# Attention values in natural orientation with pairwise transposes, in a hybrid decoder block

**Trace summary.** The page is one execution under the profiler, slowest core; times in us unless marked ns, Lnnn a source line. Parts: engine busy times, 40 slices in busy tenths (PEclk is TensorE's granted clock), DMA queues, the critical chain, the costliest instruction groups (busy, mean ns, idle before and its releaser), DMA issues.

```text
span 1746.4 us, 26316 instructions
## 1 busy us (share of the span) xinstructions
PE 1575.2 (90%) x8638; PEld 1274.5 (73%) x8638; DVE 1071.2 (61%) x1641; ACT 957.6 (55%) x1507; POOL 403.5 (23%) x404
## 2 busy tenths in 40 slices
PE   5999999999998899999989982899999999999960
PEld 2778787797888687777768872787887877878840
DVE  1543524333334444363665447799999999999937
ACT  2544526434552355454421222788888888888831
POOL 0173555264200000000000001042332322323205
PEclk8899999999999899999999985999999999999985
DMA  9234252343313220200455032899999999999935
GB/s 345 74 91 128 85 170 62 95 136 107 99 59 103 73 64 17 67 23 16 163 175 184 37 133 85 296 379 375 368 368 364 367 367 376 370 382 369 369 152 229
DMA packets 157172, 336.99 MB, mean 193 GB/s; under 512 B 19107, under 2 KB 79679, under 8 KB 156452
## 3 DMA queue, kind: packets, MB, share of 16 engines
q1 hardware_dynamic: 141512, 300.78, 48.1%
q0 software_dynamic: 15008, 34.94, 5.7%
q10 hardware_dynamic: 572, 0.19, 0.1%
HBM read 313.66 MB, written 38.96 MB: 202 GB/s over the span
## 4 chain that ended last, share of the span: by engine, by line
PE 69%; DMA 11%; DVE 9%; issue 5%; ACT 5%; SPq 1%; POOL 0%; POOLq 0%; ACTq 0%; DVEq 0%
PE bank L1358 23%; PE bank L684 13%; PE bank L600 10%; DMA e_raw<-in_w 7%; PE bank L709 6%; PE bank L915 3%; PE bank L897 3%; DVE e_lo L1346 2%; DMA g_raw<-in_w_branch_b 2%; PE bank L876 2%; ACT e_hi L1340 2%; PE bank L945 2%; PE bank L930 2%; DMA ada_w<-in_w_ada 1%; PE bank L2215 1%
## 5 line engine op out<-in xcount | busy, mean ns | idle before, releaser
L1346 DVE TENSOR_TENSOR e_lo<-e_raw,e_hi 128x1024 fp32r<-128x1024 f32 x376 | 446.3, 1224 | 25.6 <-ACT e_hi L1340 23.5
L1340 ACT ACTIVATE e_hi<-e_raw 128x1024 fp32r<-128x1024 f32 x384 | 395.4, 1054 | 98.1 <-DMA e_raw<-in_w 79.9
L1358 PE MATMUL bank<-e_hi,xT_hi 128*128 128x512 f32 x512 | 207.9, 406 | 16.9 <-DVE xT_lo L1418 16.9
L1358 PE MATMUL bank<-e_hi,xT_lo 128*128 128x512 f32 x512 | 201.6, 394 | 0.0
L1358 PE MATMUL bank<-e_lo,xT_hi 128*128 128x512 f32 x512 | 201.0, 393 | 0.0
L1544 POOL COPY idx_now<-slot_tok 128x1 int32 (+1 forms) x32 | 15.8, 495 | 623.9 <-DVE slot_tok L1685 592.4
L684 PE MATMUL bank<-h_hi,qk_hi 128*128 128x512 f32 x320 | 138.9, 434 | 4.6 <-DVE qk_lo L464 4.6
L1358 PEld LDWEIGHTS bank<-e_hi,xT_hi 128*128 128x128 f32 x512 | 97.1, 190 | 48.5 <-issue 22.8
L1557 POOL COPY dst_now<-slot_dst 128x1 int32 (+1 forms) x32 | 41.7, 1303 | 386.2 <-DVE y_e L1463 386.2
L684 PE MATMUL bank<-h_hi,qk_lo 128*128 128x512 f32 x320 | 126.2, 394 | 0.0
L684 PE MATMUL bank<-h_lo,qk_hi 128*128 128x512 f32 x320 | 126.1, 394 | 0.0
(11 more groups left out here) (298 smaller groups left out, 3476.5 us busy)
## 6 DMA issues: line engine op xcount, KB each, us to landing
e_raw<-in_w SPq DMA_DIRECT2D x384, 512.0 KB, 5.6
bg_w<-in_w_ada POOLq DMA_DIRECT2D x16, 1024.0 KB, 5.5
qk_raw<-in_w_in SPq DMA_DIRECT2D x20, 512.0 KB, 7.3
ada_w<-in_w_ada SPq DMA_DIRECT2D x4, 2048.0 KB, 17.7
gw_raw<-in_w_in SPq DMA_DIRECT2D x32, 256.0 KB, 3.1
g_tmp<-d_gate SPq DMA_DIRECT2D x8, 1024.0 KB, 4.9
y_slot<-d_y SPq DMA_DIRECT2D x16, 512.0 KB, 9.7
xt<-in_x SPq DMA_DIRECT2D x4, 1024.0 KB, 15.1
```

The costliest lines, as they stand in the source:

```text
L1340: A.activation(e_hi[i][:, :, :], e_raw[place % 6][:, :, :], ACT.Copy).then_inc(e_hi_ok, 5 if first and i == 7 else 1)
L1346: V.tensor_tensor(e_lo[i][:, :, :], e_raw[place % 6][:, :, :], e_hi[i][:, :, :].bitcast(F32), ALU.subtract).then_inc(e_lo_ok, 1)
L1358: mm = nc.tensor.matmul(dst, lhs[a], rhs[b], start=first and n == 0, stop=last and n == 2)
```

**Starting point.**

- median of 3 runs: 1748.28 us (1748.11 to 1749.03)
- profiled execution: 1748.28 us, span 1746.4 us
- TensorE busy: 1575.2 us (90%)
- VectorE busy: 1071.2 us (61%)
- ScalarE busy: 957.6 us (55%)
- GpSimd busy: 403.5 us (23%)
- mean granted TensorE clock: 0.951 of full speed

**Reference program.**

```python
mod = jax.nn.silu(c) @ w_ada[l] + b_ada[l]

def _forgetting_attention(q, k, v, log_f):
    cum = jnp.cumsum(log_f, axis=1).transpose(0, 2, 1)
    for blk in range(S // Q_BLOCK):
        logits = jnp.einsum('bqhe,bkhe->bhqk', q[:, s0:s1], k[:, :s1]) * scale
        logits = logits + cum[:, :, s0:s1, None] - cum[:, :, None, :s1]
        p = jax.nn.softmax(jnp.where(causal, logits, -jnp.inf), axis=-1)
        outs.append(jnp.einsum('bhqk,bkhe->bqhe', p.astype(v.dtype), v[:, :s1]))

ya = _forgetting_attention(qa, ka, va, log_f).reshape(B, S, FOX_WIDTH)
yd = ...            # three dilated window groups of 4 heads, merged
merged = gate_a * (ya @ w_branch_a) + gate_b * (yd @ w_branch_b)
return merged @ w_out
```

**Modification.** The value product of the forgetting heads takes the form of the dilated ones: the transposed probabilities (128x128) are the loaded operand, 64 columns of v move, and the result lies as tokens by features. VectorE divides it by the denominators, which are now a value per partition, on its way to a new tile `y_pair`. When two blocks are done, TensorE transposes them (`turn_y`) and ScalarE copies both into `y_f` (`y_out`). The broadcasts of the reciprocals and their copy (`rden_row`) go. Apart from that, GpSimd does the same elementwise work for `mod` in 5 operations instead of 9, VectorE takes the rows of `mod` after the last head norm in the first two pairs instead of before it, and the gate quota of blocks 0 to 3 is emitted after the second head's transposes as a whole.

```diff
--- before.py
+++ after.py
@@ -181,7 +181,7 @@
         probT = [at(f"probT{i}", [P, NT, P], F32, RB + 16 * KB + i * 4096) for i in range(2)]
         square = at("square", [P, HALF], F32, RB + 24 * KB)
         rs_head = at("rs_head", [P, HALF], F32, RB + 26 * KB)
-        rden_row = at("rden_row", [P, P], F32, RB + 28 * KB)
+        y_pair = at("y_pair", [P, NT, P], F32, RB + 28 * KB)
 
         qkT_hi = [at(f"qkT_hi{i}", [P, T], F32R, RS + i * 4096) for i in range(2)]
         dil_lo = [at(f"dil_lo{i}", [P, T], F32R, RY + i * 4096) for i in range(2)]
@@ -295,8 +295,8 @@
             "w_hi_ok w_lo_ok v_pe v_ev_act v_ev_dve")
         proj_pe, sq_ok, ss_pe, ln_ok, rs_ok, norm_ok = sems("proj_pe sq_ok ss_pe ln_ok rs_ok norm_ok")
         qkT_hi_ok, qkT_lo_ok = sems("qkT_hi_ok qkT_lo_ok")
-        qk_pe, min_ok, exp_ok, turn_pe, pT_act, pT_dve, pv_pe, rden_ok, rden_row_ok, y_ok = sems(
-            "qk_pe min_ok exp_ok turn_pe pT_act pT_dve pv_pe rden_ok rden_row_ok y_ok")
+        qk_pe, min_ok, exp_ok, turn_pe, pT_act, pT_dve, pv_pe, rden_ok, y_ok, yT_pe, yT_ok = sems(
+            "qk_pe min_ok exp_ok turn_pe pT_act pT_dve pv_pe rden_ok y_ok yT_pe yT_ok")
         rec_st = sems("rec_st0 rec_st1")
         val_st, val_ld = sems("val_st val_ld")
         fg_ok, fg_act, cum_pe, cum_dve, cumT_pe, cumT_ev, cum_io = sems(
@@ -365,7 +365,7 @@
             n0 = ADA_FIRST + sum(c for i, c in bg_of.items() if i < j)
             return range(n0, n0 + bg_of.get(j, 0))
 
-        BG_STEPS = 9
+        BG_STEPS = 5
 
         def pool_ada_bg(pool, n):
 
@@ -376,12 +376,8 @@
                 pool.wait_ge(bg_pe, done - 1)
             by_k = silu_c[:, :].unsqueeze(2).to_broadcast([P, KT, 256])
             for step, (out_, a, b, op) in enumerate((
-                    (w[:, 0:2, :], w[:, 0:2, :], by_k[:, 0:2, :], ALU.mult),
-                    (w[:, 2:4, :], w[:, 2:4, :], by_k[:, 2:4, :], ALU.mult),
-                    (w[:, 4:6, :], w[:, 4:6, :], by_k[:, 4:6, :], ALU.mult),
-                    (w[:, 6:8, :], w[:, 6:8, :], by_k[:, 6:8, :], ALU.mult),
-                    (w[:, 0:2, :], w[:, 0:2, :], w[:, 4:6, :], ALU.add),
-                    (w[:, 2:4, :], w[:, 2:4, :], w[:, 6:8, :], ALU.add),
+                    (w[:, :, :], w[:, :, :], by_k, ALU.mult),
+                    (w[:, 0:4, :], w[:, 0:4, :], w[:, 4:8, :], ALU.add),
                     (w[:, 0:2, :], w[:, 0:2, :], w[:, 2:4, :], ALU.add),
                     (total[:, :], w[:, 0, :], w[:, 1, :], ALU.add),
                     (total[:, :], total[:, :], bg_b[n % 2][:, :], ALU.add))):
@@ -926,36 +922,28 @@
                 if u == 0 and g > 0 and jp % 2 == 0:
                     pe.wait_ge(val_ld, VAL_LOADS[g])
                 for b in range(kw // P):
-                    v = v_dil[:, k0 // P + b, (2 * (jp % 2) + a) * E:(2 * (jp % 2) + a + 1) * E]
+                    if g < 0:
+                        v = v_fox[:, heads0 // 2, b, a * E:(a + 1) * E]
+                    else:
+                        v = v_dil[:, k0 // P + b, (2 * (jp % 2) + a) * E:(2 * (jp % 2) + a + 1) * E]
                     mm = nc.tensor.matmul(bank[:, 4, a * E:(a + 1) * E], probT[u % 2][:, b, :], v,
                                           start=(b == 0), stop=(b == kw // P - 1))
                 mm.then_inc(pv_pe, 1)
 
-            def values_turned(q):
-
-
-                for u in (2 * q, 2 * q + 1):
-                    for n, _ in turns[u]:
-                        G = gbase[jp] + n
-                        pe.wait_ge((pT_act, pT_dve)[G % 2], G // 2 + 1)
-                pe.wait_ge(y_ok, 16 * jp + 2 * q)
-                for b in range(q + 1):
-                    for a in range(2):
-                        h = slice(a * E, (a + 1) * E)
-                        nc.tensor.matmul(bank[h, 4, 0:P], v_fox[:, heads0 // 2, b, h], probT[a][:, b, :],
-                                         start=(b == 0), stop=(b == q))
-                pe.wait_ge(rden_ok, 16 * (jp - 6) + 2 * q + 2)
-                i = 2 * q % 4
-                for a in range(2):
-                    mm = nc.tensor.matmul(bank[a * E:(a + 1) * E, 4, P:2 * P], rden[:, i + a:i + a + 1].to_broadcast([P, E]),
-                                          ident, start=True, stop=True)
-                mm.then_inc(pv_pe, 2)
+            def turn_y(n):
+
+                pe.wait_ge(y_ok, 16 * jp + 4 * n + 4)
+                for i in range(2):
+                    mm = nc.tensor.transpose(bank[:, 4, i * P:(i + 1) * P], y_pair[:, 2 * n + i, :], ident)
+                mm.then_inc(yT_pe, 1)
 
             early = g <= 0
             pe_gate(jp, -3)
             proj(0)
             if jp:
                 pe.wait_ge(y_ok, 16 * jp)
+            if jp > 6:
+                pe.wait_ge(yT_ok, 4 * (jp - 6))
             for n in range(1, 4):
                 proj(n, n - 1)
             if jp == 6:
@@ -975,18 +963,22 @@
             if jp == 6:
                 pe.wait_ge(mrg_ev, 2)
             for q in range(NT):
-                between = gate_quotas[jp][q] // 2 if g < 0 else 0
+                turned = g < 0 and q in (2, 4, 6)
+                first = gate_quotas[jp][q] // 2 if g < 0 and q >= 4 else 0
                 if q + 1 < NT:
                     scores(q + 1)
                 turn(2 * q)
-                pe_gate(jp, q, between)
+                if turned:
+                    turn_y(q // 2 - 1)
+                pe_gate(jp, q, first)
                 turn(2 * q + 1)
-                pe_gate(jp, q, gate_quotas[jp][q] - between)
-                if g < 0:
-                    values_turned(q)
-                else:
-                    values(2 * q)
-                    values(2 * q + 1)
+                pe_gate(jp, q, gate_quotas[jp][q] - first)
+                if turned:
+                    pe.wait_ge(yT_ok, 4 * (jp - 6) + q // 2)
+                values(2 * q)
+                values(2 * q + 1)
+            if g < 0 and jp < 9:
+                turn_y(3)
 
         def act_pair(act, jp, j):
             g = group_of_pair(jp)
@@ -1077,6 +1069,8 @@
                 exps(1)
             for q in range(NT):
                 copies(2 * q)
+                if g < 0 and q in (2, 4, 6):
+                    y_out(act, jp, q // 2 - 1)
                 copies(2 * q + 1)
                 if q + 1 < NT:
                     exps(2 * q + 2)
@@ -1090,15 +1084,22 @@
                         act.wait_ge(mrg_ev, 2)
                         act.wait_ge(qkT_lo_ok, 40)
                         act.wait_ge(pv_pe, 144)
-                        act.wait_ge(y_ok, 112)
+                        act.wait_ge(yT_ok, 4)
                     elif q == 6:
                         act.wait_ge(qk_pe, 160)
-                        act.wait_ge(y_ok, 144)
+                        act.wait_ge(yT_ok, 12)
                     act_y_hi(Y_EARLY[q])
                 if jp == 9 and q == 4:
                     g_split_hi(0)
                 act_gate_split(jp, q)
+            if g < 0 and jp < 9:
+                y_out(act, jp, 3)
             act_gate_sigmoid(jp, NT - 1)
+
+        def y_out(act, jp, n):
+            act.wait_ge(yT_pe, 4 * (jp - 6) + n + 1)
+            nc.scalar.activation(y_f[jp - 6][:, 256 * n:256 * n + 256].rearrange("p (i t) -> p i t", i=2),
+                                 bank[:, 4, 0:2 * P].rearrange("p (i t) -> p i t", i=2), ACT.Copy).then_inc(yT_ok, 1)
 
         def dve_pair(dve, jp, j):
             g = group_of_pair(jp)
@@ -1167,15 +1168,19 @@
                 nc.vector.reciprocal(rden[:, i:i + 2], denom[:, i:i + 2]).then_inc(rden_ok, 2)
 
             def result(q):
+                i = 2 * q % 4
+                src = bank[:, 4, 0:P].rearrange("p (a e) -> p a e", a=2)
                 dve.wait_ge(pv_pe, 16 * jp + 2 * q + 2)
                 if g < 0:
-                    nc.vector.tensor_copy(rden_row[:, :], bank[:, 4, P:2 * P]).then_inc(rden_row_ok, 1)
-                    dve.wait_ge(rden_row_ok, 8 * (jp - 6) + q + 1)
-                    nc.vector.tensor_tensor(y_f[jp - 6][:, q * P:(q + 1) * P], bank[:, 4, 0:P], rden_row[:, :],
+                    if q == 0 and jp > 6:
+                        dve.wait_ge(yT_pe, 4 * (jp - 6))
+                    dve.wait_ge(rden_ok, 16 * (jp - 6) + 2 * q + 2)
+                    nc.vector.tensor_tensor(y_pair[:, q, :].rearrange("p (a e) -> p a e", a=2), src,
+                                            rden[:, i:i + 2].unsqueeze(2).to_broadcast([P, 2, E]),
                                             ALU.mult).then_inc(y_ok, 2)
                 else:
                     nc.vector.tensor_copy(rec[jp % 2][:, q, :].rearrange("p (a w) -> p a w", a=2)[:, :, 0:E],
-                                          bank[:, 4, 0:P].rearrange("p (a e) -> p a e", a=2)).then_inc(y_ok, 2)
+                                          src).then_inc(y_ok, 2)
 
             norm(0)
             split(0)
@@ -1190,9 +1195,9 @@
             minimum(0)
             minimum(1)
             if early:
-                dve_ada_bg(dve, j)
```

(14 more changed lines are left out.)

**Outcome.** New time over old: 1.0171, so slower.

| | before | changed |
|---|---|---|
| median | 1748.19 us (4 runs, 1747.89 to 1749.03) | 1778.52 us (4 runs, 1775.51 to 1780.59) |
| profiled execution | 1748.28 us, span 1746.4 us | 1783.05 us, span 1781.2 us |
| mean granted TensorE clock | 0.951 | 0.944 |
| TensorE busy | 1575.2 us | 1609.1 us |
| GpSimd busy | 403.5 us | 388.9 us |

The changed kernel takes 1.0171 times as long, 95% interval 1.0153 to 1.0188: some 30 us more.

The account below looks back on a forecast made before the run. TensorE was taken as the bound in the four forgetting-attention pairs, so work added to its stream counts nearly one for one. Attention terms sum to +22 us, GpSimd and bias rows give -1: from 1748.19 to 1769 us, range 1761 to 1778.

Parts of the forecast that it names:

- the term for GpSimd: Dilated part: merged GpSimd operations and later bias rows lie beside a TensorE that is busy anyway; -1 us together.
- the value products: Forgetting pairs: 576 records with 128-column loads take 0.105 us instead of 0.055, the wider load setting the pace; +29 us.
- the gains of the attention part: Forgetting pairs: removed broadcasts -7 us, refills about -2, shorter waits -4, set against added work; attention sum +22.
- the broadcasts: Forgetting pairs: 128 records broadcasting denominators leave TensorE's stream, -7 us, and refills at their 32 places, about -2.
- the new transposes and the ends of pairs: Forgetting pairs: 32 wide-load transposes, about +4 us; three pair ends where last transposes wait for VectorE, about +2.
- the waits that separate heads save: Before the forgetting pairs' value products: each head waits for its own copies only, saving 4 of up to 9.6 us.
- The strongest way to the other side: Forgetting pairs: wide loads hide under neighbours in long runs, 0.055 us a record as before; time 1740 us, chance of faster 0.05.

**Why the prediction was wrong: the attention part cost less than the forecast, and the GpSimd part, put at -1 us, cost 15.**

The direction was right: slower, 1778.52 us against 1748.19. The forecast was 1769 us with a range of 1761 to 1778, so the time lies outside its upper end. The sum was off in two places that partly cancel.

**The main cause has two independent halves of about equal size.** With only the GpSimd operations merged, the kernel took 1761.3 us against 1746.6; with only the attention part and the bias order changed it took 1763.4. That is +14.7 and +16.7 us, each between 10 and 18 by its interval, and the whole change measured +30.

**The step that failed is the term for GpSimd.** The prediction said that the merged GpSimd operations lie beside a TensorE that is busy anyway, and gave them and the later bias rows -1 us. The merged operations cost 15 us. The chain runs through VectorE. GpSimd's multiply over 2048 elements lasts 3.60 us; VectorE's subtraction of two SBUF tiles that starts during it lasts 3.87 us instead of 0.68, the next one 2.82 us beside the next long addition, and the gate weights that TensorE needs come late. TensorE's waits for them rose from 1.8 to 9.2 us with that edit alone. Behind the longest wait TensorE worked at a granted clock of 0.50 for some 13 us in the changed kernel; in the kernel with only this edit the lower clock came to 7.0 us of lost work, about as much as the waits, where four kernels with the short operations lost 0 to 3.6 us to it. With the nine short operations put back in the changed kernel, the last dilated pair began at 460.2 us as before, where with the long ones it began at 478.8. The Trainium skill says of this, in "SBUF — State Buffer", section "SBUF: two separate sides", that the port pair which VectorE and GpSimd share is "an exclusive lock, not a bandwidth split", kept for the whole instruction. The trace agrees: the subtraction began 0.28 us after the multiply of 3.60 us and ended 0.55 us after it, as if it had waited for its end, and so lasted 3.87 us. Beside the short operations no subtraction of this kind lasted over 1.81 us, beside the long ones eight lasted over 2 us, and this though GpSimd's own busy time fell from 403.5 to 388.9 us. The trace of the kernel before already held a hint: one of VectorE's subtractions of the gate weights took 1.77 us there, not 0.68, and TensorE had waited 1.24 us for it (timelines of VectorE and of TensorE):

```profile
200.97 1.77 DVE L639 TENSOR_TENSOR gw_lo<-gw_raw,gw_hi 128x512 fp32r<-128x512 f32 x1
```

```profile
202.79 0.50 PE L600 MATMUL bank<-h_hi,gw_hi 128*128 128x512 f32 x1 [1.24 <-DVE gw_lo L639]
```

**Right in outcome, incomplete in mechanism, and too small: the value products.** The prediction said that halving the moving columns buys nothing since the wider load sets the pace, 0.105 us a record instead of 0.055, +29 us. The measured pace was 0.11, and TensorE's time for the products, from start to start, rose by 35 us, from 33.4 to 68.6. Doubling the moving columns from 64 to 128 changed nothing (1763.38 against 1763.35 us), so the first half holds. But a load half as wide is not faster by itself: in the old form, with its 64-column loads and 128 moving columns kept, and only the two heads' products issued one head after the other, a record cost 0.11 us in a row instead of 0.055 and the kernel took 12 us more, although TensorE waited less for copies. The old pace came from the alternation between the two column halves of the array. A 128-column load fills both halves, which leaves nothing to alternate with. With that order alone the products took 18 us more and not 35, in large part because records of the two heads still ran side by side where one head's products gave way to the other's. The Trainium skill names the trick under "Performance Considerations" of "TensorEngine Tiling (Array Packing)", a swap of the operands plus column tiling where only 64 columns move, and says under "Key Properties" there that different tiles can run loads and matmuls in parallel. The trace agrees: 0.055 us a record alternating, 0.11 in a row.

**Mis-sized: the gains of the attention part.** The forecast gave it +22 us; its stage took 14.1 us more. Against the +29 for the products (measured +35) it set -9 for the broadcasts (measured -11.5), +6 for the new transposes and the ends of pairs (2.7 us of transposes and 1.3 us of waits), and -4 for the waits that separate heads save. That last term was the big miss: the gate projection, TensorE's filler between the steps of attention, and the waits behind it fell by 11.9 us, from 62.9 to 51.0. With the heads' waits separated alone, in the old form, they fell by 6.6. The list of waits counts only time in which no matmul is under way; a stall that starts while the last record's end is still modelled as busy is missing from it. It shows from start to start: the pace of the filler was 0.23 us a record undisturbed, and 0.33 on the average of the stage before. That the forecast of the attention part came as near as 5 us, +22 against +16.7, is in part luck: the products were set 6 us too low and the saved waits 8 us too low.

**The strongest way to the other side**, that wide loads hide under their neighbours at 0.055 us, did not occur: 0.11 us.

**What to carry to other kernels.**

Price an off-path engine by what it shares, not by its busy time: before merging GpSimd operations, look for VectorE operations on SBUF tiles that overlap them, how long those last, and whether TensorE waits for their results; here fewer, longer operations cost 15 us while GpSimd itself got 15 us less busy. Small matmuls on 64 output columns are worth alternating between the two halves of the array; here a reordering of the loops, or a swap of the operands that makes the load 128 wide, doubled the time of a record. And a wait of TensorE is charged twice when the granted clock falls behind it, as here behind the wait of 3.1 us.

**What the runs showed of the hardware.**

- Two 64-column float32 matmuls on different column halves ran at 0.055 us a record when they alternated, and at 0.11 us when each half's came in a row. Records for the idle half started ahead of records for the busy one that had been issued before them. A 128-column load cost 0.11 us a record whether 64 or 128 columns moved.
- A VectorE subtraction of 512 elements a partition from SBUF to SBUF, 0.68 us alone, lasted 3.87 us when it began 0.28 us after a 3.60 us GpSimd multiply that reads SBUF too.
- After 3.1 us without work TensorE's granted clock was 0.50 (1.2 GHz) for about 13 us, at full activity, and then 1.00 again. Behind a wait of 2.6 us for `qk_lo` in the kernel before it stayed at 1.00; behind the same wait in the kernel with twice the moving columns, 2.5 us there, it fell to 0.50 in a stretch of 2 us.
